# One threshold update per tile, in place of one for both tiles of a pair, in a top-k search

### Which function is being tuned?

```python
def block(args):                       # one block of 128 queries
    visible = key_pos[None, :] <= pos_q[:, None]
    rel = relu(einsum('bqhd,bsd->bqhs', qib, kif))
    iscore = einsum('bqhs,bqh->bqs', rel, wib * w_scale)
    iscore = where(visible[None], iscore, -inf)
    _, idx = lax.top_k(iscore, k_sel)  # k_sel = 256
    ...                                # softmax attention over those keys
```

### What was edited?

The semaphore of the update is split into one that DVE waits for and one that ACT waits for. GpSimd waits for DVE's count, makes and signals DVE's threshold, then waits for ACT's count and does the same for ACT. The addition over two columns becomes two over one column, and each comparison is followed by a wait for its result. At bit 31 GpSimd still waits for both counts first.

```diff
-        up = sig("at_update")
+        up_g = [sig("at_update_dve"), sig("at_update_act")]
 ...
# ACT, bit
-                        e.wait_ge(up.sem, up.at((k, j)))
+                        e.wait_ge(up_g[1].sem, up_g[1].at((k, j)))
 ...
# POOL, bit
                     e.wait_ge(cd.sem, cd.at((k, j)))
-                    e.wait_ge(ca.sem, ca.at((k, j)))
                     if j == 31:
+                        e.wait_ge(ca.sem, ca.at((k, j)))
 ...
                     else:
                         for g in range(2):
-                            e.tensor_scalar(out=drop[b][:, g:g + 1], in0=cnt[b][:, g:g + 1], scalar1=off[g], scalar2=DNF[b][:, g, j:j + 1], op0=ALU.is_lt, op1=ALU.mult).then_inc(ps_.sem, ps_.up())
-                        e.wait_ge(ps_.sem, ps_.n)
-                        if j > 0:
-                            step(e.tensor_tensor(out=cand[b], in0=candx[b], in1=drop[b], op=ALU.add), up, (k, j - 1))
-                            if j > 1:
-                                step(e.tensor_tensor(out=candx[b], in0=cand[b], in1=UPI[b][:, :, j - 2], op=ALU.add))
-                        else:
-                            step(e.tensor_tensor(out=Ti[b], in0=cand[b], in1=drop[b], op=ALU.add), up, ("fin", k))
+                            if g == 1:
+                                e.wait_ge(ca.sem, ca.at((k, j)))
+                            step(e.tensor_scalar(out=drop[b][:, g:g + 1], in0=cnt[b][:, g:g + 1], scalar1=off[g], scalar2=DNF[b][:, g, j:j + 1], op0=ALU.is_lt, op1=ALU.mult))
+                            if j > 0:
+                                step(e.tensor_tensor(out=cand[b][:, g:g + 1], in0=candx[b][:, g:g + 1], in1=drop[b][:, g:g + 1], op=ALU.add), up_g[g], (k, j - 1))
+                            else:
+                                step(e.tensor_tensor(out=Ti[b][:, g:g + 1], in0=cand[b][:, g:g + 1], in1=drop[b][:, g:g + 1], op=ALU.add), up_g[g], ("fin", k))
+                        if j > 1:
+                            step(e.tensor_tensor(out=candx[b], in0=cand[b], in1=UPI[b][:, :, j - 2], op=ALU.add))
 ...
# DVE, bit and post
-                        e.wait_ge(up.sem, up.at((k, j)))
+                        e.wait_ge(up_g[0].sem, up_g[0].at((k, j)))
 ...
-                    e.wait_ge(up.sem, up.at(("fin", k)))
+                    e.wait_ge(up_g[g].sem, up_g[g].at(("fin", k)))
```

More of the change, by code:

```diff
@@ L1117, in act @@
                         if k >= NF:
-                            e.wait_ge(up.sem, up.at(("fin", k - NF)))
+                            e.wait_ge(up_g[1].sem, up_g[1].at(("fin", k - NF)))
                         bias = 0.0
                     else:
-                        e.wait_ge(up.sem, up.at((k, j)))
+                        e.wait_ge(up_g[1].sem, up_g[1].at((k, j)))
                         bias = cand[b][:, 1:2].bitcast(F32)
@@ L1187, in pool @@
                         e.wait_ge(ps_.sem, ps_.n)
-                        e.tensor_tensor(out=cand[b][:, 0:1], in0=drop[b][:, 0:1], in1=UPI[b][:, 0, 30:31], op=ALU.add).then_inc(up.sem, up.up())
-                        step(e.tensor_tensor(out=cand[b][:, 1:2], in0=drop[b][:, 1:2], in1=UPI[b][:, 1, 30:31], op=ALU.subtract), up, (k, 30))
+                        step(e.tensor_tensor(out=cand[b][:, 0:1], in0=drop[b][:, 0:1], in1=UPI[b][:, 0, 30:31], op=ALU.add), up_g[0], (k, 30))
+                        step(e.tensor_tensor(out=cand[b][:, 1:2], in0=drop[b][:, 1:2], in1=UPI[b][:, 1, 30:31], op=ALU.subtract), up_g[1], (k, 30))
                         step(e.tensor_tensor(out=candx[b], in0=cand[b], in1=UPI[b][:, :, 29], op=ALU.add))
```

### Where does the old version spend its time?

One profiled execution on the slowest core, in us unless ns is written; L12 is line 12 of the kernel. 1 busy time (PEld: TensorE's weight loads), 2 busy tenths in 40 slices (PEclk: granted clock), 3 DMA queues, 4 the chain that ended last, 5 costly groups with the idle time before them and its releaser, 6 DMA issues. The chain is left out here.

```text
span 1797.5 us, 20327 instructions; the slowest of 8 cores (1788.8 to 1797.5 us)
## 1 busy us (share of the span) xinstructions
PE 1162.6 (65%) x5515; PEld 471.4 (26%) x5515; DVE 950.4 (53%) x1434; ACT 801.5 (45%) x1214; POOL 358.0 (20%) x1056
## 2 busy tenths in 40 slices
PE   2523558722100065465564549999879999999999
PEld 1212224300000011111110104444434444444444
DVE  2887827677998886868655533433531111111111
ACT  3632125557787597888785642221541110011100
POOL 0001020023454443535464300000001000000000
PEclk9766558855555587677776679999999999999999
DMA  7250430000000000000005308001995947334022
GB/s 162 70 94 14 75 78 1 1 0 7 6 1 0 1 1 7 7 7 7 7 13 84 53 25 118 1 1 40 260 235 81 134 74 150 105 47 71 1 71 94
DMA packets 90489, 98.97 MB, mean 55 GB/s; under 512 B 31796, under 2 KB 69720, under 8 KB 90360
## 3 DMA queue, kind: packets, MB, share of 16 engines
q0 software_dynamic: 42384, 41.69, 16.4%
q1 hardware_dynamic: 43680, 55.69, 10.8%
q10 hardware_dynamic: 4312, 0.28, 0.2%
HBM read 116.85 MB, written 21.10 MB: 77 GB/s over the span
## 5 line engine op out<-in xcount | busy, mean ns | idle before, releaser
L1241 DVE TENSOR_SCALAR_CACHE_REDUCE arena<-arena 128x1664 uint8<-128x1664 f32 (+6 forms) x224 | 316.0, 1411 | 109.5 <-POOL arena L1196 81.7
L1125 ACT ACTIVATE arena<-arena 128x1792 int8<-128x1792 f32 (+6 forms) x224 | 304.5, 1360 | 93.9 <-POOL arena L1196 86.7
L1193 POOL TENSOR_SCALAR arena<-arena 128x1 int32<-128x1 f32 x434 | 176.6, 413 | 262.0 <-DVE arena L1241 129.7
L1067 PE MATMUL psall<-arena 64*128 64x512 bf16 (+3 forms) x76 | 39.8, 524 | 268.6 <-ACT arena L1110 267.6
L1569 ACT ACTIVATE arena<-psall 128x512 f32<-128x512 f32 x88 | 52.6, 598 | 325.2 <-PE psall L1550 325.2
L1579 DVE TENSOR_TENSOR arena<-arena,psall 128x512 bf16<-128x512 f32 x88 | 60.5, 688 | 248.4 <-ACT arena L1569 248.4
L1548 PE MATMUL psall<-arena 128*128 128x512 bf16 x704 | 168.0, 382 | 0.0
L1550 PE MATMUL psall<-arena 128*128 128x512 bf16 x704 | 166.3, 379 | 0.0
L1097 PE MATMUL psall<-arena 128*128 128x512 bf16 x136 | 63.9, 470 | 150.6 <-ACT arena L1132 130.3
L1561 PE MATMUL psall<-arena 128*128 128x512 bf16 x704 | 152.3, 379 | 3.7 <-DVE arena L1579 3.7
L1132 ACT ACTIVATE arena<-psall 128x1024 bf16<-128x1024 f32 x136 | 138.4, 1023 | 14.6 <-PE psall L1089 14.2
(11 more groups left out here) (254 smaller groups left out, 1835.4 us busy)
## 6 DMA issues: line engine op xcount, KB each, us to landing
arena<-x SPq DMA_DIRECT2D x32, 512.0 KB, 11.2
arena<-w_ffn_gate POOLq DMA_DIRECT2D x10, 1024.0 KB, 10.9
arena<-w_ffn_up POOLq DMA_DIRECT2D x10, 1024.0 KB, 16.4
x_scratch<-arena SPq DMA_DIRECT2D x16, 512.0 KB, 15.4
arena<-x_scratch SPq DMA_DIRECT2D x32, 256.0 KB, 3.5
y<-arena SPq DMA_DIRECT2D x32, 256.0 KB, 2.4
arena<-w_ffn_down POOLq DMA_DIRECT2D x2, 2816.0 KB, 28.9
arena<-w_in POOLq DMA_DIRECT2D x4, 1024.0 KB, 16.5
```

Source lines behind the costliest of these rows:

```text
L1125: e.activation(out=junk_a[ca.n % 2][:, 0:width(qt)], in_=isc[qt], func=AF.Sign, bias=bias, accum_out=cnt[b][:, 1:2]).then_inc(ca.sem, ca.u ...
L1193: e.tensor_scalar(out=drop[b][:, g:g + 1], in0=cnt[b][:, g:g + 1], scalar1=off[g], scalar2=DNF[b][:, g, j:j + 1], op0=ALU.is_lt, op1=ALU.m ...
L1241: e.tensor_scalar(out=junk_d[:, 0:width(qt)], in0=isc[qt], scalar1=thr, scalar2=None, op0=ALU.is_ge, op1=ALU.add, accum_out=cnt[b][:, 0:1] ...
```

### What were the times without the change?

| | us |
|---|---|
| time, median of 3 runs | 1800.42 (1798.3 to 1800.59) |
| time of the profiled execution | 1799.13 |
| its span on the slowest core (8 cores: 1788.8 to 1797.5) | 1797.5 |
| DVE busy over the span | 950.4 |
| ACT busy over the span | 801.5 |
| POOL busy over the span | 358.0 |
| DVE / ACT / POOL busy, 450 to 550 us | 92.36 / 81.25 / 46.15 |
| DVE / ACT / POOL busy, 650 to 750 us | 76.25 / 83.74 / 43.21 |
| DVE / ACT / POOL busy, 850 to 950 us | 62.45 / 81.51 / 51.65 |

### What did the forecast say?

In the attention stage's threshold search, the prediction took neither counter, DVE or ACT, to be always last. Gains of 8 and 3 us against losses of 7 and 6 us gave +2 us: 1802 us, between 1790 and 1814.

### Did it help?

Slower: a run takes 1.4% more time than it did.

The changed kernel takes 1824.29 us (median) against 1799.36 us for the kernel before in the same comparison. The ratio is 1.0136, with an interval of [1.0119, 1.0154]: about 24.5 us slower. The prediction was 1802 us, between 1790 and 1814. (Some executions of every kernel here show a lower granted clock on one die and take longer; the ratios leave them out and the medians do not, so losses are taken from the ratios.)

The account below looks back on a forecast made before the run.

Parts of the forecast that it names:

- GpSimd's chain grows from 1.55 to about 2.05 us: GpSimd's update per bit in the threshold search: two single additions and waits after comparisons lengthen it to about 2.05 us.
- Where GpSimd sets the pace a bit costs 0.5 us more; 15 such bits, 7 us: Threshold search, bits paced by GpSimd itself: 0.5 us more each, 15 such bits allowed, 7 us lost.
- 8 us gained where DVE is busiest, since it no longer waits for ACT: Threshold search while DVE is busiest and late counts of ACT hold it: 8 us gained.
- DVE's lead ends where its work on the second tile needs ACT's last count: End of each search: DVE's lead over ACT, up to about one slot, is given back; little reaches the end.
- 6 us lost because ACT's threshold comes second: Threshold search where DVE is last and served first: some 18 of ACT's waits bind, 0.35 us each, 6 us lost.
- 3 us gained at the end, with one pair left, from ACT's shorter path: Search with one pair left, ACT last: its update skips waiting behind both comparisons, about 0.28 us, ten bits, 3 us gained.
- The way to the other side: DVE's waits for ACT bind through most of the stage, 15 of 81.7 us vanish: 1788 us; chance of faster 0.34.

### Why was the prediction too low: the mechanism was named, its reach was not counted?

The main cause of the 24.5 us is GpSimd's time per bit. A bit is one round of the search for one pair: two counts, then on GpSimd two comparisons, the additions that make the thresholds, and the preparation of the next candidate. The split makes GpSimd's work on the two tiles one chain of dependent steps, and where GpSimd can start a bit as soon as it is through with the last, a bit takes 2.08 us instead of 1.55. In the second half of the search, where the counts are narrow, DVE and ACT are quick enough that GpSimd sets the pace. Three runs show it. One more step on GpSimd in the kernel before, with both thresholds as early as ever and 1.89 us per bit, lost 14.9 us. The split without the serial chain, at 1.69 us per bit, lost 5.4 us. The split kept for the three widest pairs alone lost nothing and was 2.7 us faster than the kernel before.

The sizes fit too. Call the time from one preparation of the next candidate to the next a gap; the trace before has 202 of them, 82 behind the 120th. Raising the short ones among these 82 to 1.69, 1.89 and 2.08 us adds 5.8, 15.0 and 25.0 us. The measured losses at those three times per bit are 5.4, 14.9 and 24.5 us, with intervals of 2.9 to 7.9, 11.3 to 18.5 and 21.4 to 27.7. That they meet so closely is in part luck: the sum leaves out bits 31, 1 and 0 and takes nothing back in the long gaps, and over all 202 gaps it would be 6.9, 18.4 and 31.8 us. The short gaps ahead of the 120th left no loss.

Point by point:

- *GpSimd's chain grows from 1.55 to about 2.05 us.* Right: 2.07 to 2.08 us.
- *Where GpSimd sets the pace a bit costs 0.5 us more; 15 such bits, 7 us.* This is the step that failed, by its count and not by its price. The trace before has 41 gaps of 1.55 or 1.56 us behind its 120th, and 57 of the 82 there are shorter than 2.05; raised to that they add 23.2 us, where 7 were booked. DVE's n-th count, each kernel's taken from its own first, is 1.4 us ahead of the kernel before at n = 130 of 224 and 25.6 us behind at n = 200. The prediction had read one back-to-back bit, with two pairs in work, and gave no working for its 15. Such bits come as soon as the counts are narrow, also with three pairs in work, as in these rows of the trace before, where counts of three widths take turns:

```profile
908.34 1.15 DVE L1241 TENSOR_SCALAR_CACHE_REDUCE arena<-arena 128x896 uint8<-128x896 f32 x1 [0.94 <-POOL arena L1196]
908.78 0.58 POOL L1193 TENSOR_SCALAR arena<-arena 128x1 int32<-128x1 f32 x2 [0.30 <-POOL arena L1198]
...
909.90 0.88 DVE L1241 TENSOR_SCALAR_CACHE_REDUCE arena<-arena 128x640 uint8<-128x640 f32 x1 [0.40 <-POOL arena L1196]
910.34 0.58 POOL L1193 TENSOR_SCALAR arena<-arena 128x1 int32<-128x1 f32 x2 [0.30 <-POOL arena L1198]
...
911.45 0.61 DVE L1241 TENSOR_SCALAR_CACHE_REDUCE arena<-arena 128x384 uint8<-128x384 f32 x1 [0.67 <-POOL arena L1196]
```

- *8 us gained where DVE is busiest, since it no longer waits for ACT.* Not found. In the wide pairs the change is ahead by 1.6 us after 16 of DVE's counts and by no more after 130. From 380 to 820 us DVE's waits for its threshold hardly fell, from 25.8 us in 23 waits to 24.5 us in 37, on core 3; the first row is of the trace before, the second of the trace after:

```profile
  POOL arena L1196: 25.8, 23
...
  POOL arena L1197: 24.5, 37
```

  With the split in the wide pairs alone the gain was 2.7 us in all. That DVE's lead ends where its work on the second tile needs ACT's last count was only argued; no run tested it.
- *6 us lost because ACT's threshold comes second.* Not found as a cost of its own: with ACT served first the kernel took 1823.29 us, against 1824.29 with DVE first, and the two intervals overlap for the most part. The 0.35 us booked per wait was too small by the prediction's own terms: two waits and an addition more stand ahead of ACT's addition, 0.15 + 0.19 + 0.15 = 0.49 us. The rows have it start 1.31 us behind the first comparison (914.02 to 915.33 us) against 0.73 before, so 0.58 us later.
- *3 us gained at the end, with one pair left, from ACT's shorter path.* Not found: from the 200th count to the last, the lag hardly moves (25.6 to 25.3 us). A bit there took about 2.06 us before, set by ACT (comparisons at 1020.59 and 1022.64 us, both released by ACT). GpSimd's chain now takes as long, so the shorter path has nothing left to shorten. GpSimd's timeline of the kernel after, one pair left, shows it:

```profile
1046.84 0.19 POOL L1201 TENSOR_TENSOR arena<-arena 128x2 int32<-128x2 int32 x1
...
1047.27 0.30 POOL L1195 TENSOR_SCALAR arena<-arena 128x1 int32<-128x1 f32 x1 [0.24 <-POOL arena L1201]
...
1048.92 0.20 POOL L1201 TENSOR_TENSOR arena<-arena 128x2 int32<-128x2 int32 x1
```

From one preparation of the next candidate to the next it is 2.08 us, and the comparison between them was released by GpSimd itself, where it had waited for ACT before the change.

- *The way to the other side: some 15 of the 81.7 us that DVE waited vanish, 1788 us.* Not found: DVE's waits for its threshold rose to 104.8 us.

What makes the main error easy is GpSimd's busy share, 20% of the span and 43 to 52% in stretches of the search, which looks like ample slack; whether it misled the prediction is not on record. Busy time leaves out the waits of GpSimd for its own results, 0.14 to 0.30 us behind each dependent step. From 845 to 975 us it was busy 68.90 of 130 us before, yet from 845 to 1000 us 40 of some 63 bits began right behind its own preceding step.

### What carries over to other kernels?

For an engine that runs chains of tiny dependent instructions, do not read slack from its busy share: list the gaps between its rounds, and where many of them stand at one same smallest value the engine sets the pace, however idle it looks. What a longer chain costs can then be estimated from the trace: the amounts by which the gaps fall short of the new length, in the stretch where they pile up. And splitting one rendezvous into two frees the waiting engines only while the engine that serves them has time left; here it paid for the wide tiles and cost for the narrow ones.

### What did the runs show of the hardware?

Waits between dependent GpSimd instructions cost nearly as much as the instructions themselves when these work on one column: 0.14 to 0.24 us a wait, beside 0.19 us for an addition and 0.30 us for a comparison. Two independent comparisons together took 0.58 us and two independent additions 0.33 us; in the changed kernel the same four instructions, each waiting for the one ahead, took from 914.02 to 915.52, 1.50 us, and with one wait alone, between both comparisons and both additions, from 906.98 to 908.03, 1.05 us. The Trainium skill, "GPSIMD Engine Reference", section 2.1, says that completion gates whatever waits on an instruction's semaphore and does not hold back the next Pool instruction, and that one which reads partitions written by a different core of GpSimd in the preceding instruction can read stale bytes without such a wait. No run here left a wait out, so whether these chains need every one of theirs is not shown.

A GpSimd instruction can also be held up by DVE. In the kernel after an addition on one column, 0.19 us elsewhere, lasted until DVE's scan over two operands was through:

```profile
707.72 3.89 DVE L1269 TENSOR_TENSOR_SCAN arena<-arena 128x1792 f32<-128x1792 bf16 x1
707.93 3.67 POOL L1197 TENSOR_TENSOR arena<-arena 128x1 int32<-128x1 int32 x1
```

Scan and addition end within 0.01 us of each other (711.61 and 711.60 us). The Trainium skill, "SBUF — State Buffer", section "Who interferes with whom", has it that a DVE instruction with two SBUF inputs contends with a GpSimd instruction that reads SBUF; this trace agrees, with 3.67 us in place of 0.19. It is not the main cause of the loss: the 14 scans stand in both kernels, and before the 130th count, where the widest of them run, nothing was lost. Whether it adds a little in the narrow stretch, no run separates.
